# Last stage: half of the columns scaled by VectorE, the gate product on GpSimd, the first gathers in sequence

**Profiler page.** How to read it: one execution, slowest core, us unless ns; L and a number is a source line. 1 busy time by engine, 2 the same in 40 slices (tenths; PEclk the granted TensorE clock), 3 DMA queues, 4 the chain that set the end, 5 groups by cost and what they waited for, 6 DMA issues and landing times. The chain is left out here.

```text
span 2514.5 us, 39237 instructions
## 1 busy us (share of the span) xinstructions
PE 2263.1 (90%) x11454; PEld 1662.9 (66%) x11454; DVE 1380.7 (55%) x2350; ACT 1075.2 (43%) x1830; POOL 307.8 (12%) x387
## 2 busy tenths in 40 slices
PE   7999997869769999999698999999989399999976
PEld 4766665648558888887486665656667288888851
DVE  4223213658866755764583344433369767755657
ACT  3211213631136645654343343444331256754645
POOL 0000002640001101010110333000000011000102
PEclk8999997979879999999899999999989699999985
DMA  7566555643248867784745644232350378866956
GB/s 276 177 214 218 204 200 154 183 163 134 71 175 295 318 224 266 284 289 154 228 154 198 195 143 151 92 96 93 101 210 35 131 282 320 318 240 220 321 198 214
DMA packets 194483, 499.26 MB, mean 199 GB/s; under 512 B 19344, under 2 KB 39281, under 8 KB 187888
## 3 DMA queue, kind: packets, MB, share of 16 engines
q1 hardware_dynamic: 164910, 403.86, 46.9%
q0 software_dynamic: 18416, 64.11, 7.2%
q10 hardware_dynamic: 11058, 30.06, 3.2%
HBM read 432.41 MB, written 68.70 MB: 199 GB/s over the span
## 5 line engine op out<-in xcount | busy, mean ns | idle before, releaser
L2024 DVE TENSOR_TENSOR e_wl<-e_raw,e_wh 128x1024 fp32r<-128x1024 f32 x384 | 451.6, 1220 | 107.9 <-ACT e_wh L1936 107.5
L1936 ACT CAST e_wh<-e_raw 128x1024 fp32r<-128x1024 f32 x384 | 379.3, 1047 | 75.8 <-DMA e_raw<-in_e_gate 22.5
L1855 PE MATMUL e_psG<-e_wh,e_xh 128*128 128x512 f32 x784 | 322.0, 411 | 10.5 <-issue 7.7
L1857 PE MATMUL e_psG<-e_wh,e_xl 128*128 128x512 f32 x784 | 312.4, 398 | 0.0
L1856 PE MATMUL e_psG<-e_wl,e_xh 128*128 128x512 f32 x784 | 310.9, 397 | 0.0
L1855 PEld LDWEIGHTS e_psG<-e_wh,e_xh 128*128 128x128 f32 x784 | 149.1, 190 | 43.2 <-issue 8.7
L1857 PEld LDWEIGHTS e_psG<-e_wh,e_xl 128*128 128x128 f32 x784 | 148.7, 190 | 37.1
L1856 PEld LDWEIGHTS e_psG<-e_wl,e_xh 128*128 128x128 f32 x784 | 149.5, 191 | 32.0
L608 PE MATMUL in_ps<-in_w_upper,in_h_upper 128*128 128x512 f32 x384 | 155.7, 405 | 3.8 <-DVE in_h_lower L328 3.4
L1855 PE MATMUL e_psY<-e_wh,e_hh 128*128 128x512 f32 x392 | 155.3, 396 | 2.8 <-DVE e_hl L2047 2.8
L1857 PE MATMUL e_psY<-e_wh,e_hl 128*128 128x512 f32 x392 | 157.1, 401 | 0.0
(11 more groups left out here) (589 smaller groups left out, 4236.7 us busy)
## 6 DMA issues: line engine op xcount, KB each, us to landing
e_raw<-in_e_gate SPq DMA_DIRECT2D x32, 2048.0 KB, 11.9
e_raw<-in_e_up SPq DMA_DIRECT2D x32, 2048.0 KB, 9.2
e_raw<-in_e_down SPq DMA_DIRECT2D x32, 2048.0 KB, 8.2
x<-in_ada_w SPq DMA_DIRECT2D x40, 1024.0 KB, 5.3
yrows<-e_y ACTq DMA_DIRECT2D x49, 512.0 KB, 7.5
x<-in_cache SPq DMA_DIRECT2D x64, 320.0 KB, 3.3
a_pages<-in_cache SPq DMA_DIRECT2D x64, 320.0 KB, 3.5
qkvo<-in_out SPq DMA_DIRECT2D x48, 256.0 KB
```

Of the source, the lines that this page charges most:

```text
L1855: T.matmul(out, upper[:, k, :], wh[:, z, cols], start=k == 0, stop=False)
L1857: mm = T.matmul(out, lower[:, k, :], wh[:, z, cols], start=False, stop=k == PIECES * n - 1)
L1936: S.copy(wh[:, z, c * PC:(c + 1) * PC], raw[:, z, c * PC:(c + 1) * PC]).then_inc(s_hi[z], 1)
L2024: V.tensor_tensor(wl[:, z, at], raw[:, z, at], wh[:, z, at].bitcast(F32), ALU.subtract).then_inc(s_lo[z], 1)
```

**Old kernel.**

| what | value |
|---|---|
| runs | 2508.06, 2516.42, 2516.82 us; median 2516.42 |
| profiled execution | 2516.12 us, span 2514.5 us |
| granted TensorE clock, mean of the span | 0.936 |
| first gather of the last stage issued at | 2446.44 us |
| last copy out of PSUM starts at | 2509.10 us |
| last store issued at | 2510.11 us |

**Computes.**

```python
y = _moe(h, router_w, router_b, e_w_gate[l], e_w_up[l], e_w_down[l])   # each token: w0 * row0 + w1 * row1
x = _layer_norm(ALPHA * x + gate2 * y, ln_g[l, 1], ln_b[l, 1])

def _layer_norm(x, g, b):
    mu = x32.mean(-1, keepdims=True)
    var = jnp.square(x32 - mu).mean(-1, keepdims=True)
    return (x32 - mu) * lax.rsqrt(var + EPS) * g + b
```

**Patch.**

- TensorE and the bias rows handle only columns 0 to 511 of each prompt tile. VectorE scales columns 512 to 1023 by the reciprocal and adds the bias, from a copy of b on every partition (`right`, after `reciprocal`). The store of a tile waits for both.
- The product with the gate moves from VectorE to GpSimd's queue, in order with the gathers.
- GpSimd issued the gathers of tiles 0 to 3 at once and then each further one when its ring place was free. Now it issues gather 0, waits until it has landed, issues gather 1, does the gate product of tile 0, waits until gather 1 has landed, and issues gathers 2 to 4. After that the product of tile t is followed by the gather of tile t+4.
- On VectorE, both(1) now comes after residual(0), and both(t+2) ahead of reciprocal(t).

```diff
--- before.py
+++ after.py
@@ -2251,9 +2251,11 @@
         total, nmean, ssq, sd = (sb(n, [P, 2]) for n in ("total", "minus_mean", "sum_squares", "sd"))
         eps, diag = sb("eps", [P, 1]), sb("diagonal", [P, 2, P])
         lg, lbS, gate = sb("lg", [P, D]), sb("lb_sample", [NSAMP, D]), sb("gate", [P, 2, D])
-        lb33, both_rows, ones = sb("lb33", [33, D]), sb("lb_rows", [33, D], F32R), sb("ones33", [33, P], F32R)
+        lb33, both_rows, ones = sb("lb33", [33, HALF]), sb("lb_rows", [33, HALF], F32R), sb("ones33", [33, P], F32R)
+        lb_right = sb("lb_right", [P, HALF])
         ya, yb = sb("ya", [P, RING, D]), sb("yb", [P, RING, D])
-        psN = ctx.enter_context(nc.psum_tensor(f"c{layer}_psN", [P, 2, D], F32))
+        psN = ctx.enter_context(nc.psum_tensor(f"c{layer}_psN", [P, 2, HALF], F32))
+        s_gated, s_right, s_lbR = (sem(x) for x in ("gated", "right_ready", "lb_right_loaded"))
         s_zero, s_lb, s_lg, s_lbS, s_gate, s_gateS, s_row, s_low = (sem(x) for x in (
             "rows_zeroed", "lb_loaded", "lg_loaded", "lb_sample_loaded", "gate_loaded", "gate_sample_loaded",
             "lb_upper", "lb_lower"))
@@ -2268,16 +2270,18 @@
             r = 2 * layer + 1
             load_mods(sp, g, gate[:, 0, :], layer, GATE2, False, s_gate)
             sp.wait_ge(s_zero, 1)
-            sp.dma_start(lb33[0:1, :], g.ln_b[r:r + 1, :]).then_inc(s_lb, 16)
-            sp.dma_start(lb33[32:33, :], g.ln_b[r:r + 1, :]).then_inc(s_lb, 16)
+            sp.dma_start(lb33[0:1, :], g.ln_b[r:r + 1, 0:HALF]).then_inc(s_lb, 16)
+            sp.dma_start(lb33[32:33, :], g.ln_b[r:r + 1, 0:HALF]).then_inc(s_lb, 16)
             sp.wait_ge(s_g[0], 32)
             sp.dma_start(lg[:], g.ln_g[r:r + 1, :].broadcast_to([P, D])).then_inc(s_lg, 16)
+            sp.dma_start(lb_right[:], g.ln_b[r:r + 1, HALF:D].broadcast_to([P, HALF])).then_inc(s_lbR, 16)
             sp.wait_ge(s_cen, 1)
             load_mods(sp, g, gate[:, 1, :], layer, GATE2, True, s_gateS)
             sp.dma_start(lbS[:], g.ln_b[r:r + 1, :].broadcast_to([NSAMP, D])).then_inc(s_lbS, 16)
             if last:
                 for t in range(PT):
                     sp.wait_ge(s_x, t + 1)
+                    sp.wait_ge(s_right, t + 1)
                     sp.dma_start(g.y_prompt[t * P:(t + 1) * P, :], g.x[:, t, :]).then_inc(s_st, 16)
                 sp.wait_ge(s_x, TILES)
                 sp.dma_start(g.y_sample, g.x[0:NSAMP, PT, :]).then_inc(s_st, 16)
@@ -2292,11 +2296,27 @@
                                                  bass.IndirectOffsetOnAxis(g.dest[0:n, k, t:t + 1], axis=0)
                                                  ).then_inc(s_g[r], 16)
 
-            for t in range(RING):
+            def gated(t):
+                n, z = rows_of(t), zr[0:rows_of(t), t % RING, :]
+                if t == PT:
+                    po.wait_ge(s_gateS, 16 * BATCHES)
+                elif t == 0:
+                    po.wait_ge(s_gate, 16)
+                nc.gpsimd.tensor_tensor(z, z, gate[0:n, t // PT, :], ALU.mult).then_inc(s_gated, 1)
+
+            gather(0)
+            po.wait_ge(s_g[0], 32)
+            gather(1)
+            po.wait_ge(s_both, 1)
+            gated(0)
+            po.wait_ge(s_g[1], 32)
+            for t in range(2, RING + 1):
                 gather(t)
-            for t in range(RING, TILES):
-                po.wait_ge(s_both, t - RING + 1)
-                gather(t)
+            for t in range(1, TILES):
+                po.wait_ge(s_both, t + 1)
+                gated(t)
+                if t + RING < TILES:
+                    gather(t + RING)
 
         @block.tensor
         def _(pe):
@@ -2308,10 +2328,8 @@
                 pe.wait_ge(s_cen, t + 1)
                 if t >= 2:
                     pe.wait_ge(s_x, t - 1)
-                for a in range(2):
-                    cols = slice(a * HALF, (a + 1) * HALF)
-                    T.matmul(psN[:, par, cols], ones[:], both_rows[:, cols], start=True, stop=False)
-                    T.matmul(psN[:, par, cols], diag[:, par, :], g.x[:, t, cols], start=False, stop=True).then_inc(s_mm, 1)
+                T.matmul(psN[:, par, :], ones[:], both_rows[:], start=True, stop=False)
+                T.matmul(psN[:, par, :], diag[:, par, :], g.x[:, t, 0:HALF], start=False, stop=True).then_inc(s_mm, 1)
 
         @block.scalar
         def _(act):
@@ -2325,12 +2343,8 @@
                 S.activation(zr[0:n, r, :], ya[0:n, r, :], ACT.Copy, scale=g.weight[0:n, 0, t:t + 1]).then_inc(s_first, 1)
 
             def out(t):
-                for a in range(2):
-                    cols = slice(a * HALF, (a + 1) * HALF)
-                    act.wait_ge(s_mm, 2 * t + a + 1)
-                    S.copy(g.x[:, t, cols], psN[:, t % 2, cols])
-                act.drain()
-                act.sem_inc(s_x, 1)
+                act.wait_ge(s_mm, t + 1)
+                S.copy(g.x[:, t, 0:HALF], psN[:, t % 2, :]).then_inc(s_x, 1)
 
 
             S.activation(junk[:, 0:1], g.ones[:, 0:1], ACT.Sqrt)
@@ -2372,18 +2386,13 @@
                 V.scalar_tensor_tensor(out=z, in0=yb[0:n, r, :], scalar=g.weight[0:n, 1, t:t + 1], in1=z,
                                        op0=ALU.mult, op1=ALU.add).then_inc(s_both, 1)
 
-            def gated(t):
-                n, z = rows_of(t), zr[0:rows_of(t), t % RING, :]
-                if t == PT:
-                    v.wait_ge(s_gateS, 16 * BATCHES)
-                else:
-                    v.wait_ge(s_gate, 16)
-                v.drain()
-                V.tensor_tensor(z, z, gate[0:n, t // PT, :], ALU.mult)
+            def right(t):
+                V.scalar_tensor_tensor(out=g.x[:, t, HALF:D], in0=g.x[:, t, HALF:D], scalar=sd[:, t % 2:t % 2 + 1],
+                                       in1=lb_right[:], op0=ALU.mult, op1=ALU.add).then_inc(s_right, 1)
 
             def residual(t):
                 n, par, z = rows_of(t), t % 2, zr[0:rows_of(t), t % RING, :]
-                v.drain()
+                v.wait_ge(s_gated, t + 1)
                 V.scalar_tensor_tensor(out=z, in0=g.x[0:n, t, :], scalar=ALPHA, in1=z, op0=ALU.mult, op1=ALU.add,
                                        accum_out=total[0:n, par:par + 1])
                 v.drain()
@@ -2406,18 +2415,19 @@
             V.tensor_tensor(both_rows[32:33, :], lb33[32:33, :], both_rows[32:33, :].bitcast(F32), ALU.subtract
                             ).then_inc(s_low, 1)
             both(0)
-            gated(0)
-            both(1)
             for t in range(TILES):
                 residual(t)
-                if t + 1 < TILES:
-                    gated(t + 1)
                 if t == 0:
+                    both(1)
                     v.wait_ge(s_lg, 16)
+                    v.wait_ge(s_lbR, 16)
                 centred(t)
-                reciprocal(t)
                 if t + 2 < TILES:
                     both(t + 2)
+                reciprocal(t)
+                v.drain()
+                if t < PT:
+                    right(t)
             v.wait_ge(s_lbS, 16)
             v.drain()
             n, par = NSAMP, PT % 2
```

**Predicted.** TensorE and VectorE were taken to bound the last stage almost equally; +4.5 us at tile 1, +0.5 to +1 over gather tiles, -2.5 over the last four and -1 to 0 at the end gave 2517 us, range 2509 to 2524.

**After the run.** Change in run time: +0.70%.

The changed kernel takes 2530.51 us (median of six runs, 2529.12 to 2535.79) where the kernel before takes 2516.19 us beside it (six runs, 2508.06 to 2519.05). The ratio is 1.0070 with a 95% interval of 1.0057 to 1.0082: slower by 14 to 21 us. The time lies above the predicted range of 2509 to 2524 us.

A forecast was written before the change was run, and what follows sets the result against it.

The forecast's parts named there:

- TensorE and VectorE were nearly equal limits, and half of TensorE's work would stop limiting: Last stage: TensorE started a tile every 5.45 us, VectorE took about 5.42; TensorE's work would halve to about 2.7 us.
- VectorE would need about 4.8 us a tile: VectorE, last stage: loses 1.22 us product and 0.2 us drain, gains 0.65 to 0.8 us scale; saves 0.6 us.
- GpSimd's product would take 1.9 us: Gate product moved to GpSimd in the last stage: 1.90 us, as a product of this shape took before.
- GpSimd's queue would set the pace while gathers remain, 6 us a tile: Tiles 1 to 4: GpSimd's product plus two gather issues take about 6 us, losing 0.5 us on each tile.
- The start would cost 4.5 us at tile 1: Start of the last stage: gathers wait for earlier landings, so tile 1's residual sum starts about 4.5 us later.
- The last four tiles would win 2.5 us back: Last four tiles of the last stage: 2.5 us less over all four.
- The sum of +1 to +2 us: Whole kernel: losses at tile 1 and the gather tiles, less gains later, make it 0.1% slower.
- The way to a slower kernel, with 2531 us as its time: If GpSimd's product took 4 to 5 us beside VectorE's SBUF use, every tile follows GpSimd; slower: chance 0.07.

**Why the prediction was wrong.**

The main cause of the slowdown is that VectorE's operations, which read two tensors in SBUF, the on-chip memory, stand still while GpSimd's gate product runs. That costs 13.9 us, where the last stage grew by 17.2 us, from 68.1 to 85.3. With the product replaced by a GpSimd memset of the same 2.34 us, which reads nothing, at the same place, VectorE's scale of 512 columns fell from 2.81 to 0.75 us, a tile from 6.95 to 4.9 us, and the stage from 85.3 to 71.4 us. The second cause is the start: with the gathers issued at once again and the first two gate products on VectorE, as before the change, the stage fell by 8.9 us to 76.4. With both costs taken out it took 62.5 us, against 68.1 before the change. So the rest of the change, with a gate product that disturbs nothing, gains 5.6 us, and 13.9 + 8.9 - 5.6 gives the 17.2 us.

**TensorE and VectorE were nearly equal limits, and half of TensorE's work would stop limiting: right.** TensorE's matmuls had no gap before, with 5.45 us of work in a 5.45 us tile; after the change they take 2.8 us of a 6.95 us tile. The granted clock was 0.5 of full speed, 1.2 GHz, in both.

**VectorE would need about 4.8 us a tile: right as a sum of its own work, wrong as a period.** This is the step that failed. The sum of the forecast took the product off VectorE and gave it to GpSimd as if the two engines only met through semaphores, so it counted nothing for VectorE standing still. With the memset in the product's place the period was 4.9 us, so the sizes of the terms were right (the scale, put at 0.65 to 0.8 us, is 0.75). The product adds about 2.06 us to it: VectorE pays 2.81 us instead of 0.75 for the scale, in order to save a product of 1.22 us and a drain, a wait for its own earlier writes, of some 0.2 us. With the product back on VectorE, and the gathers still in sequence, a tile took 6.29 us, and the stage was 6.4 us shorter than in the changed kernel.

In the late tiles the scale takes 2.81 us beside the product and 0.75 us beside the memset, and with only the product moved, a product that begins after a VectorE operation takes 3.27 us instead of 2.35. The Trainium skill states the rule, in "SBUF — State Buffer", section "Who interferes with whom": a VectorE instruction with two SBUF inputs contends with a GpSimd instruction that reads SBUF, and not with one that only writes it, and the one that loses blocks fully and does not share. The traces agree with both halves. The rows of the trace before the change give the price, as an estimate: every VectorE operation of the stage with 1024 columns reads two SBUF tensors, and VectorE had no idle time in which a product of 1.9 us or more could have hidden, so about 4.8 + 1.9 = 6.7 us a tile; 6.95 were measured. That trace also had the effect itself, in another stage: a VectorE subtraction of 512 columns took 0.69 us alone and 1.65 us beside a GpSimd product.

**GpSimd's product would take 1.9 us: mis-sized.** It took 2.35 us in all nine tiles. The duration was read from a product in another stage whose second operand is an 8-column tile spread over the row; whether that makes it shorter was not tried. The Trainium skill, "GPSIMD Engine Reference", section "Elementwise — side-by-side cycle accounting", gives 4497 ns for a two-input add of 2048 columns; half of that is an estimate of 2.25 us, nearer to what was measured.

**GpSimd's queue would set the pace while gathers remain, 6 us a tile: not what bound the tiles.** After the start VectorE never waited for a product. In a late tile the product lies ready 4.6 us before the sum that reads it.

**The start would cost 4.5 us at tile 1: right direction, half the size.** It cost 8.9 us. The length of a landing was right: 5 us were taken from the end of a gather's issue to its rows, and tile 1's second gather, issued until 2453.02, had its rows there at 2458.13, 5.1 us later. The gate product of tile 1, forecast for 21.6 to 23.6 us after the first gather, began after 23.5 us. It was done after 25.9 us, though, where the forecast had the residual sum of tile 1 start after 23.4 (18.9 before the change, and 4.5). And VectorE came to that sum only after 27.8 us, since other work stands ahead of it in its queue: the sum of tile 2's two rows, which needs a third landing and met the product of tile 1, so that it took 2.83 us instead of 1.28, and then the new scale of tile 0. With the gathers in sequence and nothing else changed, the sum of tile 1 began 6.7 us late and the stage was 8.4 us longer.

**The last four tiles would win 2.5 us back: wrong sign.** Tiles 4 to 7 each followed the one before in 6.95 us, against 5.42 before the change, a loss of 1.5 us each; tile 8, of the sample tokens, lost nothing, since no product ran beside the scale ahead of it. At the very end the stage won 3.6 us, where up to 1 us was expected, since the matmuls and copies of the last tiles no longer trail behind VectorE.

**The sum of +1 to +2 us: a slip, too small to matter.** The terms as written add up to +1.5 to +3 us, and 0.5 us on each of four gather tiles is 2 us, not 0.5 to 1. Either way the sum stays far from the 17.2 us measured.

**The way to a slower kernel, with 2531 us as its time: the number came by luck.** It had every tile follow a GpSimd product of 4 to 5 us. The product took 2.35 us; it was VectorE's own instructions that took longer, and 8.9 us of the loss came from the start.

**What to carry to other kernels.**

Before an elementwise product goes from VectorE to GpSimd, count the VectorE work that will run beside it and how much of it reads SBUF: here a product of 1.22 us was taken off a VectorE that had no idle time, and 2.06 us of standing still came onto it. An operation in a trace that takes several times as long in some tiles as in others (2.81 and 0.75 us here), with a GpSimd product beside it each time, shows this at a glance; it is counted as busy and not as a wait. And a wait for a landing between gathers costs issue and landing together for each link of the chain (in the changed kernel the gathers of the first three tiles began 7.1 and 8.4 us apart), for any tile whose work stands behind it in a queue in order.

**What the hardware showed that was not expected.**

The trace before the change already had VectorE standing still beside a GpSimd product, in an earlier stage. A subtraction of 512 columns with two inputs in SBUF takes 0.69 us in seven of its eight places and 1.65 us in the eighth. A scale of 1024 columns by one number a row, which reads one tensor only, takes 0.75 us in six of its eight places, and 1.17 and 1.45 us in the others. Each longer one has a GpSimd product of 1.3 us beside it; the lines at 1406.20 and 1569.79 us are undisturbed:

```profile
1406.20 0.69 DVE L3495 TENSOR_TENSOR a_w_nope_lower<-a_w_nope,a_w_nope_upper 128x512 fp32r<-128x512 f32 x1 [3.50 <-ACT a_w_nope_upper L3356]
...
1460.03 1.27 POOL L3107 TENSOR_TENSOR mixT<-mixT 128x512 f32<-128x512 f32 x1 [1.01 <-issue]
1460.21 1.65 DVE L3495 TENSOR_TENSOR a_w_nope_lower<-a_w_nope,a_w_nope_upper 128x512 fp32r<-128x512 f32 x1 [3.50 <-ACT a_w_nope_upper L3356]
...
1515.15 1.28 POOL L3105 TENSOR_TENSOR mixT<-mixT 128x512 f32<-128x512 f32 x1
...
1515.54 1.45 DVE L3564 TENSOR_SCALAR x<-x,a_rinv 128x1024 f32<-128x1024 f32 x1
...
1569.79 0.75 DVE L3564 TENSOR_SCALAR x<-x,a_rinv 128x1024 f32<-128x1024 f32 x1
```

So it is not only operations with two SBUF inputs that stand still: one with a single tensor went from 0.75 to 1.45 us. No run was made to part the two kinds.

The one that waits is not always VectorE. With only the product moved to GpSimd and TensorE left with all columns, the residual sum began 0.15 us ahead of the product in each late tile and took its usual 1.21 us, while the product took 3.27 us instead of 2.35; the centring that came next then took 2.94 us instead of 1.28. That fits the statement of the same section of the Trainium skill that order decides who blocks. Two places do not fit it as the records stand, both in the changed kernel:

```profile
2472.27 3.92 DVE L2405 SCALAR_TENSOR_TENSOR x<-c_z,c_minus_mean,c_lg 128x1024 f32<-128x1024 f32 x1
...
2472.73 2.36 POOL L2305 TENSOR_TENSOR c_z<-c_z,c_gate 128x1024 f32<-128x1024 f32 x1
...
2478.22 3.53 DVE L2396 SCALAR_TENSOR_TENSOR c_z<-x,c_z 128x1024 f32<-128x1024 f32 x1
2478.30 2.35 POOL L2305 TENSOR_TENSOR c_z<-c_z,c_gate 128x1024 f32<-128x1024 f32 x1
```

The centring begins 0.46 us ahead of the product by the records and the residual sum 0.08 us, and yet each waits for the whole of it (3.92 us instead of 1.28, and 3.53 instead of 1.22) while the product keeps its length. Spans on GpSimd are rough in such traces, and in both places its queue had just finished a gather issue; whether the product held VectorE up before its record begins was not tried and stays open.
